# The last tile's first weight units loaded one phase earlier, into buffers that its mixing part has left

### What is the reference?

```
proj = rms_norm(x) @ w_in                    # 1024 x 2560, split into u, g (recurrent group) and q, k, v
y    = [rms(gelu(g) * rg_lru(conv(u))), rms(attention(q, k, v))]
x    = x + y @ w_out                         # the mixing part ends here
xn   = rms_norm(x)
x    = x + (silu(xn @ w_gate) * (xn @ w_up)) @ w_down     # feed-forward part; d_ff = 2816
out  = rms_norm(x) * norm_final
```

### Which lines change?

Ten of the sample tile's 22 gate and up blocks, g0 to g4 and u0 to u4, are no longer loaded through the ring. GpSimd issues them in phase 16, slots 50 to 61, each with a semaphore of its own, into ten places of 4 KB per partition: four in tmp, two in upre, three in X and one in ya. Each load follows the waits that say the mixing part has left its place. TensorE reads chunks f = 0 to 9 of the sample tile from there. The ring's next users, g5, u5 and so on, move up by ten numbers. In GpSimd's stream of phase 17 the stores of the last prompt tile's four blocks of y stand at slots 56 to 59 instead of 1 to 4.

```diff
+NEX = 10
@@ the planner's loads of the feed-forward part
                 if ck[0] in "gu":
                     take_f((ck[0], j, ck[1]), s % 4)
-                    if ck[1] % 2 == 0:
+                    if ck[1] % 2 == 0 and j == J - 1 and ck[1] < NEX:
+                        early[ck[0], ck[1] // 2] = len(early)
+                    elif ck[1] % 2 == 0:
                         f_loads.append([(j, ck[0], ck[1] // 2), (ck[0], j, ck[1] + 1), now + 2])
@@ places
+        s_early = [sem("early%d" % i) for i in range(NEX)]
+        upre_flat, xlast = upre[:].rearrange("p c l -> p (c l)"), X[:, (J - 1) % 2, :, :]
+        early_places = ([ahead[:, b, :] for b in range(4)] + [upre_flat[:, 1024 * b:1024 * b + 1024] for b in range(2)] +
+                        [xlast[:, b, :] for b in (1, 2, 3)] + [ya[:, 1:3, :].rearrange("p a f -> p (a f)")])
+        early_place = lambda i: early_places[i].bitcast(BF16)
@@ TensorE, feed_forward
-                    if f % 2 == 0:
-                        f_loaded(j, ck[0], f // 2)
-                    wv = fw[:, fslot[j, ck[0], f // 2] % NFW, :].rearrange("p (k a c) -> p a k c", k=8, a=2)
+                    if j == J - 1 and f < NEX:
+                        n = early[ck[0], f // 2]
+                        pe.wait_ge(s_early[n], 16)
+                        place = early_place(n)
+                    else:
+                        if f % 2 == 0:
+                            f_loaded(j, ck[0], f // 2)
+                        place = fw[:, fslot[j, ck[0], f // 2] % NFW, :]
+                    wv = place.rearrange("p (k a c) -> p a k c", k=8, a=2)
@@ GpSimd
+            def load_early(n):
+                if n < 4:
+                    g.wait_ge(g_yl, 4 * J)
+                    g.wait_ge(g_y2, 4 * J)
+                    g.wait_ge(g_hp, 4 * J)
+                    g.wait_ge(g_w, GW[J])
+                elif n < 6:
+                    g.wait_ge(d_cv, 16 * J)
+                    g.wait_ge(g_w, GW[J])
+                elif n < 8:
+                    g.wait_ge(d_ck, 2 * NS)
+                else:
+                    g.wait_ge(a_cv, 4 * NS)
+                key = next(k for k, i in early.items() if i == n)
+                g.dma_start(out=early_place(n), in_=scratch(key)).then_inc(s_early[n], 16)
...
+            early_at = {50: 4, 51: 5, 52: 0, 53: 1, 54: 2, 55: 3, 57: 6, 58: 7, 60: 8, 61: 9}
             for p in range(J + 2):
                 for s in range(NSLOTS):
...
+                    if p == J - 1 and s in early_at:
+                        load_early(early_at[s])
...
-                    if p >= 2 and 1 <= s <= tiles[p - 2]["nb"]:
-                        store(p - 2, s - 1)
+                    s0 = 56 if p == J else 1
+                    if p >= 2 and s0 <= s < s0 + tiles[p - 2]["nb"]:
+                        store(p - 2, s - s0)
```

More of the change, by code:

```diff
@@ L229, in take_m @@
         mn[mlast] += 1
-    xload_at = {}
+    xload_at, early = {}, {}
     for p in range(J + 2):
```

### Where does the old version spend its time?

The page is one execution under the profiler, slowest core; times in us unless marked ns, Lnnn a source line. Parts: engine busy times, 40 slices in busy tenths (PEclk is TensorE's granted clock), DMA queues, the critical chain, the costliest instruction groups (busy, mean ns, idle before and its releaser), DMA issues.

```text
span 3272.2 us, 58728 instructions; the slowest of 8 cores (3251.9 to 3272.2 us)
## 1 busy us (share of the span) xinstructions
PE 3091.7 (94%) x18298; PEld 1527.1 (47%) x18298; DVE 1613.2 (49%) x2422; ACT 1463.0 (45%) x2671; POOL 854.8 (26%) x1466
## 2 busy tenths in 40 slices
PE   4699899999999999999999999999999999999984
PEld 1345345454444545454444545444454545445442
DVE  4454454545555454555546464554646455553432
ACT  3345263452626354362626345272625526263331
POOL 4233131322313122231312122141223223132131
PEclk9899999999999999999999999999999999999996
DMA  9899966757555554755565464665556465554957
GB/s 165 173 192 209 202 163 158 203 135 199 161 171 162 166 182 113 220 167 171 162 182 173 124 212 132 188 177 166 182 150 198 126 201 154 171 177 119 274 157 222
DMA packets 198153, 569.45 MB, mean 174 GB/s; under 512 B 21528, under 2 KB 61024, under 8 KB 197856
## 3 DMA queue, kind: packets, MB, share of 16 engines
q1 hardware_dynamic: 124928, 436.84, 46.9%
q0 software_dynamic: 71616, 128.03, 16.2%
q10 hardware_dynamic: 1312, 0.81, 0.1%
HBM read 524.65 MB, written 68.24 MB: 181 GB/s over the span
## 4 chain that ended last, share of the span: by engine, by line
PE 85%; DMA 7%; issue 2%; POOL 2%; ACT 1%; DVE 1%; SPq 1%; ACTq 0%; DVEq 0%; POOLq 0%
PE psF L629 34%; PE psF L645 17%; PE psM L663 13%; PE psM L782 7%; PE psM L675 4%; DMA fw<-wsc 3%; PE psM L713 3%; PE psO L741 2%; PE psM L612 2%; PE psM L717 2%; DMA fw<-w_up 1%; PE psM L684 1%; PE psM L766 0%; DMA fw<-w_down 0%; DMA fw<-w_gate 0%
## 5 line engine op out<-in xcount | busy, mean ns | idle before, releaser
L629 PE MATMUL psF<-ffnT,fw 128*128 128x512 bf16 (+1 forms) x5984 | 1320.9, 372 | 53.6 <-DMA fw<-wsc 38.3
L629 PEld LDWEIGHTS psF<-ffnT,fw 128*128 128x128 bf16 x5984 | 562.5, 99 | 683.8 <-issue 72.4
L645 PE MATMUL psF<-fw,hT 128*128 128x512 bf16 (+1 forms) x2860 | 665.4, 381 | 8.7 <-DVE X L1042 4.7
L663 PE MATMUL psM<-actT,mw 128*128 128x512 bf16 (+1 forms) x2176 | 494.0, 371 | 5.0 <-ACT gbuf L859 3.3
L645 PEld LDWEIGHTS psF<-fw,hT 128*128 128x128 bf16 (+1 forms) x2860 | 271.7, 98 | 333.6 <-issue 46.0
L825 ACT ACTIVATE scr<-psF 128x512 f32<-128x512 f32 (+1 forms) x374 | 214.0, 572 | 459.7 <-PE psF L629 457.7
L1034 DVE SCALAR_TENSOR_TENSOR hT<-scr,psF 128x512 bf16<-128x512 f32 (+1 forms) x374 | 246.9, 660 | 254.9 <-PE psF L629 221.6
L1030 DVE SCALAR_TENSOR_TENSOR scr<-scr,psF 128x512 f32<-128x512 f32 (+1 forms) x374 | 244.8, 655 | 227.3 <-ACT scr L825 227.0
L944 ACT ACTIVATE pT<-psM 128x512 bf16<-128x512 f32 x464 | 252.2, 595 | 186.5 <-PE psM L717 175.3
L663 PEld LDWEIGHTS psM<-actT,mw 128*128 128x128 bf16 x2176 | 207.3, 98 | 255.2 <-issue 14.3
L1229 POOL TENSOR_SCALAR st<-st 128x1 f32<-128x1 f32 (+1 forms) x195 | 52.0, 267 | 1019.6 <-ACT xsb L977 538.6
(11 more groups left out here) (152 smaller groups left out, 3276.4 us busy)
## 6 DMA issues: line engine op xcount, KB each, us to landing
fw<-wsc SPq DMA_DIRECT2D x512, 512.0 KB, 5.7
mw<-wsc SPq DMA_DIRECT2D x234, 512.0 KB, 6.0
y_prompt<-X POOLq DMA_DIRECT2D x64, 512.0 KB, 7.8
tmp<-x_prompt POOLq DMA_DIRECT2D x56, 512.0 KB, 6.8
X<-x_prompt POOLq DMA_DIRECT2D x56, 512.0 KB, 5.4
wsc<-fw SPq DMA_DIRECT2D x32, 512.0 KB, 9.9
fw<-wsc SPq DMA_DIRECT2D x32, 256.0 KB, 3.2
wsc<-mw SPq DMA_DIRECT2D x14, 512.0 KB, 10.4
```

The lines of the kernel that those rows point to most:

```text
L629: i = pe.matmul(psF[t][:, TS], lhsT=wv[:, f % 2, k, :], rhs=ffnT[:, k, TS], start=(k == 0), stop=(k == 7))
L645: i = pe.matmul(psF[t][0:nr, :], lhsT=hT[:, kf, b * 128:b * 128 + nr], rhs=wv[:, kf % 4, :], start=(kf == 0), stop=(kf == NF - 1))
L663: i = pe.matmul(psM[t][:, TS], lhsT=wv[:, m % 2, k, :], rhs=actT[:, k, TS], start=(k == 0), stop=(k == 7))
```

### How long did it take before?

| What | us |
|---|---|
| Runs of the kernel before | 3282.46, 3283.24, 3296.72 (median 3283.24) |
| The profiled execution's own time | 3273.79 |
| Its span, slowest core (core 1) | 3272.2 |
| Spans of the 8 cores | 3251.9 to 3272.2 |
| Granted TensorE clock, mean of the span | 0.982 to 0.984 of full speed |
| Busy over the span: TensorE, VectorE, ScalarE, GpSimd | 94%, 49%, 45%, 26% |
| Share of the 16 DMA engines: SyncE's queue, GpSimd's queue | 46.9%, 16.2% |
| Phase 17's first matmul; last matmuls; end of the span | 3190.1; 3255.2; 3272.2 |

### Did it help?

The edit hardly moved the run time (-0.35%).

| | Before | After |
|---|---|---|
| Median of 20 runs, us | 3284.22 | 3272.75 |
| Profiled execution, own time, us | 3273.79 | 3268.40 |
| Its span, slowest core | 3272.2 (core 1) | 3266.9 (core 6) |
| Phase 17, mean over 8 cores (range), us | 62.5 (61.0 to 64.7) | 52.7 (51.4 to 54.6) |
| Phase 16's down projection, mean (range), us | 58.0 (57.6 to 59.4) | 58.6 (57.6 to 59.3) |

The changed kernel takes 0.9965 of the time before, 95% interval 0.9948 to 0.9981: 11.5 us less, 6 to 17. The medians above contain a few disturbed runs; the ratio leaves them out. That is within 0.5%, where the forecast put it with 0.75, and the forecast gain was 14.2 us. The profiled execution was to go to 3259.6 us and took 3268.40; part of that is where its slowest core stood when the last stage began.

What follows compares the result with a forecast made beforehand. Phase 17 was taken as bound by weight-block loads. With ten blocks off the ring, u7 landing at 3210.0 and 29.5 us of blocks behind it, the gain is 14.2 us: median 3283.24 to 3269.0 us, range 3262 to 3278.

Steps and rivals of the forecast that it cites:

- the blocks' pace: Phase 17 ends when last weight blocks land, at 1.79 us a block; u7's landing to d(1,4) takes 29.5 us.
- Part 1: Phase 17: ten blocks leave the ring, 17.9 us less transfer; ring stays full until TensorE works through early chunks.
- Part 2: Start of phase 17: y stores run directly behind GpSimd's fourth scale, so g4 starts 1.1 us earlier (0 to 1.3).
- the cross-check: Same phase 17 gain summed otherwise: 17.9 us for blocks plus 7.2 for stores, less about 11 with ring idle and refilling.
- rival 4: Phase 17's y stores really go at the end, keeping 7.2 us among down blocks; gain 7 us; 3 in 100.
- Part 3: Phase 17: ring restarts when g5's place frees; u7 issued about 3206.5, lands 3.5 us later; d(1,4) 14.2 us earlier.
- Behind d(1,4): After the last weight block lands nothing changes up to the span's end, 18.4 us after 3253.76.
- rival 2: Phase 17's weight stream no faster than 2.07 us a block or starts late; gain 6 to 10 us; 18 in 100.
- Part 4: Phase 16: ten early loads and their GpSimd issues fit in spare time, cost 0; 6.5 us if cover were gone.
- the DMA share that I gave as a sign: Phase 16, 3155 to 3185 us: DMA share near 0.6 to 0.7 instead of 0.35 if the forecast is right.
- Rivals 1: Early loads starve phase 16's ring; full price 3.7 us slower, 3277.5 us for the profiled execution; 5 in 100.
- Rival 3: TensorE becomes the bound of phase 17's down projection; gain 17 us, up to 20; 17 in 100.

Runs made afterwards that it cites:

- the kernel with odd blocks: Changed kernel, but the ten early blocks are g_i and u_i with odd i; phase 17 47.5 us, ratio 0.9947 to the kernel before.
- the kernel with the early loads unused: Kernel before plus the ten early loads in phase 16, places unread, TensorE taking all blocks from the ring; phase 17 62.5 us, phase 16's down projection 58.5.
- stores first: Changed kernel with the y stores back at slots 1 to 4, early loads kept; phase 17 52.7 us, ratio 0.9973 to the kernel before.

### Why the prediction came out as it did

*What bounds the end, and the blocks' pace.* As forecast. On core 6 the time from u7's landing to d(1,4) is 3247.6 - 3218.45 = 29.15 us, forecast 29.5; over the cores it is about 30.

*Part 1, the shut ring.* As forecast in kind: from 0.24 us into phase 17 to 15.5 or later no core issues a ring load, and the kernel with odd blocks shows by 5.2 us that this costs.

*Part 2, the stores.* The stores follow the scales at once, as said. The term of 1.1 us at g4 measured 0.7, since the third and fourth scale, now beside VectorE's final steps, took 1.38 us each and not 0.56; and for phase 17 the place is worth nothing that can be measured (52.7 both ways). The 7.2 us in the cross-check were mis-sized: the kernel without them shows 3.6. That number stood only in the cross-check of the sum and in rival 4.

*Part 3, the restart.* Two errors. The ring's restart came at 15.5 to 15.7 us into the phase, forecast 16.4: TensorE was back at full clock when it reached g5 (nine chunks in 2.96 us, 0.33 each), where I had priced a full-clock chunk at 0.43 from the phase's first, gappy instructions. From g4's start to the issue of u7 it took 6.1 us instead of 7.2, which more than made up for the 0.4 that g4 was late against the forecast. And u7 landed after 6.0 us on average where I took 3.5: **this is the step that failed.** The row that I took it from the earlier trace rows has loads that go out one at a time; the restart sends four within 2.6 us. The 6.0 lies nearer to the other end that I had named, 6.8. Together -0.7 + 2.5 = 1.8 us, plus 0.5 in the pace.

*The base.* The second miss is not in the mechanism. I took the sum against core 1, the slowest, whose phase 17 was 64.7 us; the mean of the cores was 62.5. So 14.2 - 2.3 - 2.2 = 9.7, and the profiles show 62.5 - 52.7 = 9.8. A core that is slowest in one run owes part of that to its own bad luck in the stretch, and the next run's slowest is another core.

*Behind d(1,4).* "Nothing changes" was wrong by 0.8 us: from the last down matmul's start to the end of the span it took 18.2 us on average instead of 17.4, nearly all of it in GpSimd's final DRAIN. The working had no term for it.

*What the number is worth.* A time within 0.5% says little about the mechanism. The stages on all cores give 9.8 us less in phase 17 and 0.8 more behind it, about 9 us. That lies below the 11 to 16.4 of the forecast and within rival 2's 6 to 10, and "within 0.5%" would have held for either; the ratio's 6 to 17 us doesn't tell them apart. That its middle, 11.5, falls into the forecast's own range is luck, as far as the stages tell.

*Part 4, phase 16.* Cost 0 within phase 16, as forecast, shown by the kernel with the early loads unused. The slowing that was argued against the change did happen: the ring's loads in the last 35 us of the stage landed in a median of 5.7 us over the eight cores instead of 3.8, 10.6 at most, and 21 us of lead covered it. Wrong was the DMA share that I gave as a sign: 0.6 to 0.7 from 3155 to 3185 forecast, 0.88 measured, though the bytes are those forecast (263 against 97 GB/s over 30 us are 5.0 MB). Rivals 1 and 4 are refuted, by the unused loads and by the trace. Rival 2, a slow stream or a late start with a gain of 6 to 10 us, holds in part: the pace was not 2.07 us a block, but u7 came late, and the 9.8 us lie in its range. Rival 3 didn't occur in the kernel after; TensorE ran the down projection at a granted clock of 0.95 and still waited for blocks.

### What carries over to other kernels?

When blocks are moved out of a prefetch ring into fixed places, don't give them to the first uses in a row: the ring is full and idle while they last, and then starts empty. Interleave them with the ring's blocks; here that was worth 5.2 us for no other change. And price a gain that sits in one stage by the mean of that stage over all cores, not by the slowest core's row.

A queue of small issues in front of a tiny instruction that another engine waits for can cost more than a large transfer: 16 stores of about 0.5 us each on GpSimd cost TensorE 7 to 8 us, as the gap also took its clock down.

Issues have a price where nobody looks for it: each early load on GpSimd added 0.08 us to the program's end.

### What did the runs show of the hardware?

A block of 512 KB landed in 4.5 us on average when nothing else was in the queue, and in 5.2 ("stores first") or 6.0 us (the kernel after) with three loads behind it, all longer than the 3.5 us seen in phase 16.

GpSimd's power instruction on one column (L1246) took 0.56 us, and 1.38 us when it ran beside VectorE's final step over 1024 columns; the kernel before has no such step over 0.57 us on any core, the kernel after has two at 1.38 on each of the eight.

After an idle of 5.6 us TensorE's next 16 matmuls of 512 columns took 4.94 us on one core and 6.27 on another with no wait, which moves a whole phase by 1.3 us from core to core.

GpSimd's final DRAIN took 8.32 us without early loads, 9.14 us with ten more loads on its queue and 9.46 us with fourteen, the same on all eight cores.
